# An expert loop with its rows turned one tile further ahead, and a router-weight wait moved to its first use

## What was changed

In the output projection the wait for w_r goes from ahead of all of it to the routing product. At its end the sort of the last tile but one goes ahead of the last transposes, and the warming transposes ahead of the expert tiles are cut from 40 to 10. In the expert loop TensorE turns the rows of tile j+2 instead of j+1 and does so behind the down product; ScalarE and VectorE do the second half of a weight split right behind the activation of the tile, ahead of the parts of x and h, and ScalarE's copy of y comes last; each half of a split reads the table for itself. GpSimd gathers one pair of tiles further ahead in its own order. The last tile no longer gathers and turns a tile that doesn't exist.

```diff
--- before.py
+++ after.py
@@ -622,8 +622,6 @@
             pairs(pe, KT, branch)
-            pe.wait_ge(wr_ready, 1)
-
             def out_part(i, steps):
                 tok = slice(i * P, (i + 1) * P)
                 for k in steps:
@@ -654,6 +652,7 @@
             def route(i):
                 pe.wait_ge(ht0_ready, i + 1)
                 pe.wait_ge(ht1_ready, i + 1)
+                pe.wait_ge(wr_ready, 1)
                 for k in range(KT):
                     last = mm(bk(6)[:, i * NR:(i + 1) * NR], h_t[:, i % 2, k, :], w_r[:, k, :], start=k == 0, stop=k == KT - 1)
                 last.then_inc(routed, 1)
@@ -694,9 +693,9 @@
                 out_part(i, (6, 7))
+            sort_slots(TT - 2)
             pe.wait_ge(h_ready, TT)
             turn_h(TT - 1)
-            sort_slots(TT - 2)
             route(TT - 1)
             keep_warm(WARM // 2)
             rank(TT - 1)
@@ -711,7 +710,7 @@
                 last = mm(bk(1)[0:1, n * NJ:(n + 1) * NJ], cols3[:, n:n + 1], cst[:, C_ID:C_ID + NJ], start=True, stop=True)
             last.then_inc(rows_ready, 1)
             sort_last(1)
-            keep_warm(WARM)
+            keep_warm(WARM // 4)
             pe.wait_ge(plan_ready, 1)
@@ -766,22 +765,28 @@
                                      (GUC + k, slice(c * HALF, (c + 1) * HALF)), k == 0, k == 1)
                 last.then_inc(down_done, 1)
-            def expert_pair(r):
+            def expert_pair(r, last=False):
                 for s in range(2):
                     j = r * 2 + s
-                    first = isinstance(r, int) and j == 0
                     gate_up(j, s)
-                    turn_x(j + 1, 1 - s, r + s)
-                    if not first:
-                        down(j - 1, 1 - s)
+                    down(j - 1, 1 - s)
+                    if not last:
+                        turn_x(j + 2, s, r + 1)
                     turn_h(j, s)
             turn_x(0, 0, 0)
-            expert_pair(0)
-            expert_pair(1)
-            with pe.Fori(2, more + 1) as r:
+            gate_up(0, 0)
+            turn_x(1, 1, 0)
+            turn_h(0, 0)
+            gate_up(1, 1)
+            turn_x(2, 0, 1)
+            down(0, 0)
+            turn_x(3, 1, 1)
+            turn_h(1, 1)
+            with pe.Fori(1, more) as r:
                 expert_pair(r)
+            expert_pair(more, last=True)
             down(more * 2 + 1, 1)
@@ -999,23 +1004,24 @@
                 after(act, y_stored[s], r * 16)
                 fn(y_sb[:, s, :].rearrange("p (c n) -> p c n", c=2), bank[3][:, :, :], ACT.Copy).then_inc(y_copied, 1)
+            def split_next(j, part):
+                before = table(act, T_EXP, j, NE - 1)
+                new = table(act, T_NEW, j + 1, 1)
+                with act.If(new == 1):
+                    keep_ew_hi(before, j, part)
+
             def expert_pair(r, last=False):
                 for s in range(2):
                     j = r * 2 + s
-                    first = isinstance(r, int) and j == 0
                     if not (last and s == 1):
-                        before = table(act, T_EXP, j, NE - 1)
-                        new = table(act, T_NEW, j + 1, 1)
-                        with act.If(new == 1):
-                            keep_ew_hi(before, j, FIRST_BLOCKS)
+                        split_next(j, FIRST_BLOCKS)
                     gate_sig(j, s)
-                    keep_xt_hi(j + 1, 1 - s)
-                    if not first:
-                        keep_y(j - 1, 1 - s, r - 1 + s)
+                    if not (last and s == 1):
+                        split_next(j, SECOND_BLOCKS)
+                    if not last:
+                        keep_xt_hi(j + 2, s)
                     keep_ht_hi(j, s)
-                    if not (last and s == 1):
-                        with act.If(new == 1):
-                            keep_ew_hi(before, j, SECOND_BLOCKS)
+                    keep_y(j - 1, 1 - s, r - 1 + s)
             act.wait_ge(wo_done, TT)
             keep_ew_hi(-1, 0, (0, 4))
@@ -1025,9 +1031,19 @@
             keep_xt_hi(0, 0)
             act.wait_ge(plan_ready, 1)
             more = act.value_load(texp_i[0:1, T_PAIRS:T_PAIRS + 1], min_val=5, max_val=13) + 2
-            expert_pair(0)
-            expert_pair(1)
-            with act.Fori(2, more) as r:
+            split_next(0, FIRST_BLOCKS)
+            gate_sig(0, 0)
+            keep_xt_hi(1, 1)
+            keep_ht_hi(0, 0)
+            split_next(0, SECOND_BLOCKS)
+            split_next(1, FIRST_BLOCKS)
+            gate_sig(1, 1)
+            keep_xt_hi(2, 0)
+            split_next(1, SECOND_BLOCKS)
+            keep_xt_hi(3, 1)
+            keep_ht_hi(1, 1)
+            keep_y(0, 0, 0)
+            with act.Fori(1, more) as r:
                 expert_pair(r)
             expert_pair(more, last=True)
             keep_y(more * 2 + 1, 1, more)
@@ -1406,21 +1422,23 @@
                 after(dve, he_turned, j - 1)
                 v.tensor_tensor(he[:, s, :], ha[:, s, :], bk(2 + s)[:, DE:2 * DE], ALU.mult).then_inc(he_ready, 1)
+            def split_next(j, part):
+                before = table(dve, T_EXP, j, NE - 1)
+                new = table(dve, T_NEW, j + 1, 1)
+                with dve.If(new == 1):
+                    keep_ew_lo(before, part)
+
             def expert_pair(r, last=False):
                 for s in range(2):
                     j = r * 2 + s
-                    first = isinstance(r, int) and j == 0
                     if not (last and s == 1):
-                        before = table(dve, T_EXP, j, NE - 1)
-                        new = table(dve, T_NEW, j + 1, 1)
-                        with dve.If(new == 1):
-                            keep_ew_lo(before, FIRST_BLOCKS)
+                        split_next(j, FIRST_BLOCKS)
                     hidden(j, s)
-                    keep_xt_lo(j + 1, 1 - s)
+                    if not (last and s == 1):
+                        split_next(j, SECOND_BLOCKS)
+                    if not last:
+                        keep_xt_lo(j + 2, s)
                     keep_ht_lo(j, s)
-                    if not (last and s == 1):
-                        with dve.If(new == 1):
-                            keep_ew_lo(before, SECOND_BLOCKS)
             keep_ew_lo(-1, (0, 3))
             dve.wait_ge(sorted_, TT + 1)
@@ -1429,9 +1447,18 @@
             keep_ew_lo(-1, (3, NEC))
             dve.wait_ge(plan_ready, 1)
             more = dve.value_load(texp_i[0:1, T_PAIRS:T_PAIRS + 1], min_val=5, max_val=13) + 2
-            expert_pair(0)
-            expert_pair(1)
-            with dve.Fori(2, more) as r:
+            split_next(0, FIRST_BLOCKS)
+            hidden(0, 0)
+            keep_xt_lo(1, 1)
+            keep_ht_lo(0, 0)
+            split_next(0, SECOND_BLOCKS)
+            split_next(1, FIRST_BLOCKS)
+            hidden(1, 1)
+            keep_xt_lo(2, 0)
+            split_next(1, SECOND_BLOCKS)
+            keep_xt_lo(3, 1)
+            keep_ht_lo(1, 1)
+            with dve.Fori(1, more) as r:
                 expert_pair(r)
             expert_pair(more, last=True)
@@ -1555,15 +1582,18 @@
             gather(1, 1, 0, 1)
             gather(2, 0, 1, 2)
             gather(3, 1, 1, 3)
-            scatter(0, 0, 0, 4)
-            with pool.Fori(1, more) as r:
+            gather(4, 0, 2, 4)
+            gather(5, 1, 2, 5)
+            scatter(0, 0, 0, 6)
+            with pool.Fori(1, more - 1) as r:
                 for s in range(2):
-                    gather(r * 2 + (s + 2), s, r + 1, r * 4 + (2 * s + 1))
-                    scatter(r * 2 + (s - 1), 1 - s, r - 1 + s, r * 4 + (2 * s + 2))
-            gather(more * 2 + 2, 0, more + 1, more * 4 + 1)
-            scatter(more * 2 - 1, 1, more - 1, more * 4 + 2)
-            scatter(more * 2, 0, more, more * 4 + 3)
-            scatter(more * 2 + 1, 1, more, more * 4 + 4)
+                    gather(r * 2 + (s + 4), s, r + 2, r * 4 + (2 * s + 3))
+                    scatter(r * 2 + (s - 1), 1 - s, r - 1 + s, r * 4 + (2 * s + 4))
+            scatter(more * 2 - 3, 1, more - 2, more * 4 - 1)
+            scatter(more * 2 - 2, 0, more - 1, more * 4)
+            scatter(more * 2 - 1, 1, more - 1, more * 4 + 1)
+            scatter(more * 2, 0, more, more * 4 + 2)
+            scatter(more * 2 + 1, 1, more, more * 4 + 3)
```

## The computation

```python
D_MODEL, SEQ, N_EXPERTS, D_EXPERT, TOP_K_INNER = 1024, 1024, 16, 256, 2

def _hier_moe(u, w_rg, b_rg, w_re, b_re, w_gate, w_up, w_down):
    t = u.reshape(-1, d)
    g_prob = softmax(t @ w_rg + b_rg)
    g_top, g_idx = lax.top_k(g_prob, 1)
    e_logits = (t @ w_re).reshape(-1, N_GROUPS, EXPERTS_PER_GROUP) + b_re
    e_sel = jnp.take_along_axis(e_logits, g_idx[:, :, None], axis=1)[:, 0]
    e_top, e_idx = lax.top_k(e_sel, TOP_K_INNER)
    e_w = softmax(e_top) * g_top
    gates = ...                       # e_w at the two chosen experts, 0 elsewhere
    hg = einsum('nd,edf->nef', t, w_gate)
    hu = einsum('nd,edf->nef', t, w_up)
    h = silu(hg) * hu * gates[:, :, None]
    return einsum('nef,efd->nd', h, w_down)

h = h + mixed @ w_o
h = h + _hier_moe(_rms_norm(h, ffn_norm_g), ...)
y = _rms_norm(h, final_norm_g)
```

## The kernel as it stood

| | before |
|---|---|
| device time, median of 3 | 942.45 us (941.26 to 944.29) |
| the profiled execution: its own time / its span | 941.51 / 939.7 us |
| TensorE busy | 839.6 us, 89% of the span |
| VectorE busy | 467.2 us, 50% |
| ScalarE busy | 404.0 us, 43% |
| GpSimd busy | 198.9 us, 21% |
| share of TensorE in the chain of work that ended last | 74% |
| mean granted TensorE clock | 0.954 |

### Profiler output for the unedited kernel

The page is one execution under the profiler, slowest core; times in us unless marked ns, Lnnn a source line. Parts: engine busy times, 40 slices in busy tenths (PEclk is TensorE's granted clock), DMA queues, the critical chain, the costliest instruction groups (busy, mean ns, idle before and its releaser), DMA issues.

```text
span 939.7 us, 14622 instructions
## 1 busy us (share of the span) xinstructions
PE 839.6 (89%) x4259; PEld 697.9 (74%) x4260; DVE 467.2 (50%) x953; ACT 404.0 (43%) x664; POOL 198.9 (21%) x251
## 2 busy tenths in 40 slices
PE   6999998999999999999939999979888998998930
PEld 6899996777777777688838888767666876776720
DVE  6512214343343432455465667675577456557616
ACT  7311114665555553211134333335566456466514
POOL 0218602111111100000000000032344454353510
PEclk9999999999999999999979999979998999899975
DMA  8331111121121121744333323145899799889758
GB/s 304 49 82 45 45 45 60 53 90 67 67 89 67 67 90 45 298 161 162 120 127 143 113 91 113 68 158 165 288 303 342 230 261 262 273 264 337 185 119 321
DMA packets 40418, 144.88 MB, mean 154 GB/s; under 512 B 4720, under 2 KB 5104, under 8 KB 40384
## 3 DMA queue, kind: packets, MB, share of 16 engines
q1 hardware_dynamic: 28096, 100.53, 29.0%
q0 software_dynamic: 7808, 27.14, 12.8%
q10 hardware_dynamic: 4480, 16.78, 4.7%
HBM read 109.27 MB, written 35.16 MB: 154 GB/s over the span
## 4 chain that ended last, share of the span: by engine, by line
PE 74%; DVE 9%; DMA 5%; ACT 4%; issue 4%; DVEq 2%; ACTq 1%; SPq 0%; POOLq 0%; POOL 0%
PE bank L444 13%; PE bank L445 13%; PE bank L446 13%; PE bank L731 5%; PE bank L733 4%; PE bank L732 4%; PE bank L640 3%; PE bank L642 3%; PE bank L641 3%; PE bank L537 2%; DVEq L322 2%; DVE ew_lo L1386 2%; ACT ew_hi L980 2%; PE bank L658 1%; PE bank L725 1%
## 5 line engine op out<-in xcount | busy, mean ns | idle before, releaser
L444 PE MATMUL bank<-u_hi,w_hi 128*128 128x512 f32 (+2 forms) x496 | 181.4, 366 | 2.4 <-ACT sig L891 2.3
L445 PE MATMUL bank<-u_lo,w_hi 128*128 128x512 f32 (+2 forms) x496 | 178.5, 360 | 0.0
L446 PE MATMUL bank<-u_hi,w_lo 128*128 128x512 f32 (+2 forms) x496 | 177.4, 358 | 0.0
L1386 DVE TENSOR_TENSOR ew_lo<-ew_raw,ew_hi 128x1024 f32 (+1 forms) x96 | 112.1, 1221 | 37.9 <-ACT ew_hi L980 37.9
L1074 DVE TENSOR_TENSOR w_lo<-raw,w_hi 128x1024 fp32r<-128x1024 f32 x34 | 48.5, 1426 | 118.1 <-ACT w_hi L797 118.1
L444 PEld LDWEIGHTS bank<-u_hi,w_hi 128*128 128x128 f32 x496 | 93.2, 188 | 14.0 <-issue 3.3
L446 PEld LDWEIGHTS bank<-u_hi,w_lo 128*128 128x128 f32 x496 | 93.3, 188 | 11.1
L445 PEld LDWEIGHTS bank<-u_lo,w_hi 128*128 128x128 f32 x496 | 93.3, 188 | 9.9
L980 ACT ACTIVATE ew_hi<-ew_raw 128x1024 f32 (+1 forms) x96 | 94.3, 1053 | 12.6 <-issue 7.9
L731 PE MATMUL bank<-ew_hi,x_hi 128*128 x192 | 82.2, 428 | 14.2 <-DVE x_lo L1390 13.8
L1534 POOL COPY idx_s<-idx 128x1 int32 (+1 forms) x25 | 24.1, 966 | 303.9 <-DVE idx L1353 296.8
(11 more groups left out here) (242 smaller groups left out, 1608.5 us busy)
## 6 DMA issues: line engine op xcount, KB each, us to landing
ew_raw<-w_gu SPq DMA_DIRECT2D x64, 512.0 KB, 6.4
raw<-w_seq SPq DMA_DIRECT2D x34, 512.0 KB, 3.3
ew_raw<-w_d SPq DMA_DIRECT2D x32, 512.0 KB, 8.0
sig_scratch<-sig ACTq DMA_DIRECT2D x16, 512.0 KB, 2.6
sig<-sig_scratch ACTq DMA_DIRECT2D x8, 1024.0 KB, 5.0
acc_scratch<-h SPq DMA_DIRECT2D x9, 512.0 KB, 2.6
u_scratch<-u SPq DMA_DIRECT2D x9, 512.0 KB, 2.9
x_in<-x SPq DMA_DIRECT2D x8, 512.0 KB, 7.1
```

What stands on the lines that cost most here:

```text
L444: mm(dst, wh, hi[:, cols], start=first, stop=False)
L445: mm(dst, wh, lo[:, cols], start=False, stop=False)
L446: return mm(dst, wl, hi[:, cols], start=False, stop=last_)
L1386: v.tensor_tensor(w[1], ew_raw[:, c, :], w[0].bitcast(F32), ALU.subtract).then_inc(ew_lo_ready, 1)
```

## Measured

The edit saved 3.4% of the run time.

| | before | after |
|---|---|---|
| device time, median | 942.74 us | 910.75 us (907.8 to 912.91, 4 runs) |
| ratio, 95% interval | | 0.966 (0.962 to 0.969) |
| the profiled execution: its own time / its span | 941.51 / 939.7 us | 912.13 / 910.3 us |
| mean granted TensorE clock | 0.954 | 0.969 |

The kernel became 32 us faster. That is outside the predicted range, on the fast side.

A forecast was written before the change was run, and what follows sets the result against it. The prediction took TensorE, waiting in program order for VectorE, to bound the kernel where the change touches it. Savings of 9.5 + 3 + 0.5 + 5 = 18 us gave 942.5 to 924.5 us, range 914 to 935.

The forecast's parts named there:

- the loop's term: In the expert loop, x_lo waits leave TensorE's path and new costs are table reads and second-half splits; net 5 us saved.
- wait for w_r moved: Ahead of the output projection, TensorE starts each step as its wo_lo block is ready; 9.5 of 14.2 us saved.
- sort ahead of the last transposes: Ahead of the experts, the slot sort placed before the last transposes adds perhaps 0.5 us of saving.
- 10 warming transposes instead of 40: Ahead of the experts, 40 take 4.53 us and ten about a quarter; about 3 us come free.
- he stays held, since one-tile experts stay tied to their loads: In the expert loop, the 11.0 us of he waits remain where VectorE is stuck in weight splits; DMA share 0.85.
- x_lo leaves the path: In the expert loop, turning rows a tile further ahead takes x_lo, 13.8 us of TensorE waits, off the path.
- the losing side: At 15 expert changes, late loads stall the down product 1.6 us each and the clock falls; 953 us, chance of slower 0.04.

## Afterwards

### Why the prediction missed: the direction was right, the loop's term three times too small

The prediction said 924.5 us, in a range from 914 to 935. The kernel took 910.75 us instead of 942.74. Its terms, beside what the two profiled executions, 29.4 us apart, show:

| term | predicted | in the traces | how read |
|---|---|---|---|
| wait for w_r moved | 9.5 | 8.1 | first output tile at 497.23, then 489.14 us |
| sort ahead of the last transposes | 0.5 | 1.9 | expert table made at 621.84, then 611.86 us: 10.0, less 8.1 |
| 10 warming transposes instead of 40 | 3 | 3.3 | first expert product at 631.95, then 618.69 us: 13.3, less 10.0 |
| expert loop | 5 | 15.3 | 274.5 us, then 259.2 us |
| end of the kernel | 0 | 0.8 | what is left of 29.4 |

**The main cause.** The expert loop's new order gave the largest part, 15.3 us in the traces. TensorE stood 5.8 us less in the loop, and was busy 9.5 us less on the same products, because its clock stayed up for more of the time (0.98 instead of 0.95). With the expert loop of before on all engines (the old loop, in what follows) and everything outside it changed, the kernel took 926.2 us where before took 939.6 on that chip. The kernel after, at 0.966 of before, would take about 907.5 us there, which gives the loop about 19 us; the other 13.4 us lie outside it.

**Outside the loop the sum was right.** 13 us were predicted and 13.3 read from the traces. With only the w_r wait moved the kernel was 7.9 us faster. The w_r term was 1.4 us too high; part of that is the clock, since TensorE, started on the first wo_lo block at 475.2 us, ran at the low level until about 481 us, and before only from 484.3 until about 488 us.

**The step that failed: he stays held, since one-tile experts stay tied to their loads.** The prediction let the waits for he stay, with VectorE stuck in weight splits and the splits tied to their loads, and so counted a net 5 us for the loop. The waits fell from 11.0 to 4.7 us, and the loop gave 15.3. The loads were a small part: in the loop before ScalarE waited 4.4 us for them ahead of a split, in the loop after 7.4. What held he was the program order of ScalarE and, behind it, VectorE through a change of expert. ScalarE's wait for the down product ahead of its y copy, in total over the loop of before, then ScalarE and VectorE from one he to the next in the kernel before, at a change between two one-tile experts:

```profile
ACT y_sb L1000 <- PE bank L733: 49.0, 24, 5.3
```

```profile
709.33 0.42 DVE L1407 TENSOR_TENSOR he<-ha,bank 128x256 f32<-128x256 f32 x1
709.67 1.22 DVE L1390 TENSOR_TENSOR x_lo<-bank,x_hi 128x1024 fp32r<-128x1024 f32 x1
...
710.74 1.02 ACT L1000 ACTIVATE y_sb<-bank 128x1024 f32<-128x1024 f32 x1 [1.86 <-PE bank L733]
711.66 0.38 ACT L995 ACTIVATE h_hi<-bank 128x256 fp32r<-128x256 f32 x1
711.92 5.80 ACT L980 ACTIVATE ew_hi<-ew_raw 128x1024 f32 x6
712.07 0.42 DVE L1396 TENSOR_TENSOR h_lo<-bank,h_hi 128x256 fp32r<-128x256 f32 x1 [1.18 <-ACT h_hi L995]
713.28 3.52 DVE L1386 TENSOR_TENSOR ew_lo<-ew_raw,ew_hi 128x1024 f32 x3 [0.79 <-ACT ew_hi L980]
...
718.31 3.50 DVE L1386 TENSOR_TENSOR ew_lo<-ew_raw,ew_hi 128x1024 f32 x3 [1.51 <-ACT ew_hi L980]
...
722.24 0.42 DVE L1407 TENSOR_TENSOR he<-ha,bank 128x256 f32<-128x256 f32 x1
```

And in the kernel after:

```profile
692.48 2.00 ACT L985 ACTIVATE ew_hi<-ew_raw 128x1024 f32 x2 [1.44 <-PE bank L732]
692.87 0.42 DVE L1423 TENSOR_TENSOR he<-ha,bank 128x256 f32<-128x256 f32 x1
...
694.59 3.49 DVE L1402 TENSOR_TENSOR ew_lo<-ew_raw,ew_hi 128x1024 f32 x3 [1.29 <-ACT ew_hi L985]
...
697.13 1.03 ACT L1005 ACTIVATE y_sb<-bank 128x1024 f32<-128x1024 f32 x1
698.00 1.22 DVE L1406 TENSOR_TENSOR x_lo<-bank,x_hi 128x1024 fp32r<-128x1024 f32 x1
...
699.14 0.41 DVE L1412 TENSOR_TENSOR h_lo<-bank,h_hi 128x256 fp32r<-128x256 f32 x1
699.47 2.35 DVE L1402 TENSOR_TENSOR ew_lo<-ew_raw,ew_hi 128x1024 f32 x2
...
704.57 0.42 DVE L1423 TENSOR_TENSOR he<-ha,bank 128x256 f32<-128x256 f32 x1
```

Before, ScalarE waited 1.86 us for the down product ahead of its y copy, and h_hi and the splits stood behind (49.0 us of such waits in the 24 tiles, 3.5 us in the kernel after). So VectorE stood ahead of h_lo and again ahead of its splits, and began the second half of the split 3.95 us after he (709.33 to 713.28). After, ScalarE splits first and copies y last, VectorE begins 1.7 us after he (692.87 to 694.59), and the step from one he to the next goes from 12.9 to 11.7 us. Three such steps that follow one another take, from turn_h to turn_h of TensorE, 38.6 us before and 35.7 after. With the old loop and only the split moved early and the y copy last they take 35.5 us, and with everything of after but the early split 39.7. In the old loop with these two moves the he waits fell from 10.9 to 3.7 us. No run moved one of the two without the other in the old loop, so their shares are not shown.

**The step that was right but brought little: x_lo leaves the path.** The prediction took the x_lo waits off by turning rows a tile further ahead. In the loop these waits fell from 11.1 to 1.6 us, but 8.6 us came up in their place as waits of "issue" ahead of the gate and up products (1.6 to 10.2 us). At 705.6 us in the kernel after, TensorE's sequencer reads the expert table (0.30 us) behind turn_h, and its next product starts at 706.80; before, the read passed while TensorE waited for x_lo. That the other waits of this kind are the table read too is not shown. With all of the new order but the early split, the kernel took 934.2 us, 8 us more than with the old loop.

**The clock was priced only on the losing side.** The prediction let the clock fall if the down product stood at the changes of expert, which did not come (TensorE has no wait for h_lo in the kernel after), but gave nothing for a clock that stays up. In the kernel before, the product behind a he wait of 2.03 us and an x_lo wait of 1.27 us takes 0.79 us instead of 0.49: that is the low level, 1.2 GHz.

```profile
722.71 0.44 PE L753 MATMUL bank<-cst,he 128*128 128x128 f32 x2 [2.03 <-DVE he L1407]
724.42 0.79 PE L731 MATMUL bank<-ew_hi,x_hi 128*128 x1 [1.27 <-DVE x_lo L1390]
```

The mean granted clock in the loop rose from 0.95 to 0.98, and the same products cost TensorE 9.5 us less busy time, of which about 0.9 is the transposing of the tile that doesn't exist. The other 5.8 us of the loop's gain are standing time. That standing brings the clock down was shown by itself: with 192 idle transposes added to the old loop and no data wait removed, the clock in the loop was 0.98 where a kernel with the same loop and only the w_r wait moved had 0.94, and the loop was longer by 1.0 us only. Beside the same kernel without them the time was 2.2 us longer, within the noise, and the mean clock over the whole span rose less, from 0.957 to 0.965 in four executions to 0.965 to 0.969. The Trainium skill, "TensorE: Matmul & The Clock Gate", section "What's actually happening", says that a gate sets the clock by how busy TensorE has been recently; the trace agrees (0.94 without the idle transposes, 0.98 with them).

**What is needed together.** The parts don't add up. In the old loop, the split moved early and the y copy put last gave 4.3 us (921.9 against 926.2). The new order without the early split lost 8, and all of it gave about 19. Early splits fill the time in which ScalarE would otherwise wait for the transposes behind the down product: that wait is 75.0 us without them and 32.8 us with them. GpSimd's further gathers are the third part: with its old order put back in the kernel after, TensorE waited 81.4 us for xg and the kernel took 1010.7 us, since each gather stood behind a scatter, the scatter behind the copy of y, and that copy behind the transposes that wait for the gather before. The prediction said nothing of GpSimd's order.

**What stays open.** No run moved the split or the y copy by itself. No run combines the two with the further gathers and rows turned one tile ahead, so how much of the last 14 us or so (921.9 to about 907.5, which is 0.966 of 939.6) is the gathers' and how much the turning's was not measured. In the three changes of expert above, turning the rows further ahead shows no gain (35.5 us without it, 35.7 with it). Nor was the extra table read in each half of a split priced by itself.

### What to carry to other kernels

When an engine waits for another, follow the late engine's own program order, and that of the engine which feeds it, from one hand-over to the next before blaming the loads: here 1.2 us at one change of expert lay in the order of instructions. When a shorter wait is predicted, price the TensorE clock it keeps up, which here was more than the wait itself, and look at what instruction is hidden under the wait, since it comes to light when the wait goes. A reorder that makes one result later (here y) has to be followed through every queue that stands behind it, down to the transfers: the loop's new order in the other three engines took about 19 us off with the gathers moved and put about 82 us on without (1.074 of before, against 0.987 with the old loop).

### What the runs showed of the hardware

- A read of the table by a sequencer takes about 0.30 us, and TensorE's next product comes 1.2 us after the read begins (705.6 to 706.80 us). At 682.2 us the same read is followed by a product at 683.42. These are two of 14 waits, 10.2 us in all, that no semaphore explains; the others were not followed one by one.
- GpSimd's order bound two transfers that share no data: a gather issued behind a scatter came 3.5 us after it (712.60 and 716.06 us). The Trainium skill, "PSUM — Partial Sum Buffer", section "Engine vs sequencer instructions", says that the queues of ScalarE, VectorE and GpSimd are strictly first in, first out; the trace agrees, with 81.4 us of TensorE's time at stake.
- 192 idle transposes, about 22 us at the 0.11 us that one of a burst took (40 in 4.53 us), left a loop of 274.1 us at 275.1 us, compared across two chips, and the kernel 2.2 us longer on one chip (928.4 and 926.2 us). TensorE stood 19.3 us in that loop instead of 28.0, and its clock was 0.98 instead of 0.94.
